# Expert matmuls of a routed layer: two half-width column strips against one full-length pass, with the weight layout that goes with each

## The chip, the cores and the metric

The kernel runs on one core of one Trainium2 chip, in one launch. The time is device microseconds of that core from the first to the last of its work; three runs of the kernel before gave 1113.38, 1116.0 and 1118.88 us, median 1116.0. The profiled execution is the first of them, 1113.38 us, of which the profile's span (first to last instruction) is 1111.5 us.

## The reference

One decoder layer is computed for 512 prompt tokens and 8 x 4 sample tokens together, 544 rows of width 1024, all in float32. A pooling branch and an RWKV-7 branch come first, and their merged result is added to the rows. Then comes the part that this case is about, a mixture of experts: each row picks one of 4 groups and 2 of the 8 experts in it, so 2 of 32.

```python
glog = (hf @ w_rg) + b_rg;  pg = softmax(glog) at its best group
elog = (hf @ w_re) + b_re, cut to the 8 experts of that group
tv, ti = lax.top_k(elog, 2);  pe = softmax(tv) * pg
for e in range(32):
    hid = silu(hf @ e_gate[e]) * (hf @ e_up[e])      # (rows, 256)
    y = y + comb[:, e:e + 1] * (hid @ e_down[e])     # (rows, 1024)
```

`e_gate` and `e_up` are 1024 x 256 for each expert and `e_down` is 256 x 1024, 1 MB each, so 3 MB an expert and 96 MB in all. A last stage normalises the rows again, gates a per-layer embedding with a 1024 x 1024 matrix (`w_ple_gate`), adds it and normalises.

## The kernel before

The program has two halves. `mixer` runs to about 640 us and holds both branches; `experts` holds routing, the experts and the last stage. The change touches only `experts`.

Five engines run their own instruction streams and meet at semaphores. TensorE makes the matmuls and transposes into the eight PSUM banks; VectorE and ScalarE take them out; GpSimd issues the indirect transfers (a scatter of the routing table `tabd`, and gathers of rows); SyncE issues the weight loads. The order on each engine is written out by hand, nothing is scheduled by a planner.

Work is cut into blocks of `CAP` = 64 rows. Block b is expert b for the first 32 blocks; experts with more than 64 rows would get further blocks, in multiples of `U` = 4, and with these inputs there are none: each of the three weight loads occurs 32 times. `wexp` holds four experts' weights (slot k of 4, 6144 floats a partition: gate, up, down). `load_expert` fills a slot with three transfers; the first four experts are loaded at the start of the half, and after that SyncE loads expert b + 4 when `block_ready` says that block b has made its last matmul.

TensorE's loop is `step`: `gate_up(b)`, `turn(b + 1)`, `down(b - 1)`, `turn_hidden(b)`.

- `turn` (L1746) transposes the 64 gathered rows of the next block, eight transposes, into bank 0; VectorE's `take_x` (L1607) multiplies them by the norm's gain into `xgT`.
- `gate_up` (L1755) has 64 columns of `xgT` as its stationary operand, so half of the array's 128 columns. It is cut in two strips: `s` = 0 and 1 are the first and second 128 hidden units, each a matmul of 128 gate and 128 up columns (256 moving columns), and their outputs go to partitions 0 to 63 and 64 to 127 of one bank.
- ScalarE's `sigm` (L1428) and two VectorE products (L1611, L1613, `swiglu`) make `hid`, 128 partitions x 128.
- `turn_hidden` (L1764) is one 128 x 128 transpose, ScalarE's `take_hidT` (L1432) takes it out.
- `down` (L1773) makes the 1024 output columns in two strips `q` of 512, which again go to the two halves of the partitions of one bank.
- ScalarE's `take_y` (L1439) copies 128 x 512 to `yb`, and `store_y` (L1445) writes it with two transfers to `yd` in DRAM.

Every float32 matmul shows as two MATMUL records, so 16 matmuls of `gate_up` are 32 records. A transpose shows as one.

The layout in `wexp` follows the strips: a partition's gate weights are one run of 2048 floats (8 KB, contiguous in DRAM too), then the up weights likewise, then the down weights as two runs of 1024 (hidden units p and 128 + p).

After the loop GpSimd waits until all blocks are stored and gathers each row's two expert results from `yd` (L1386). SyncE loads `w_ple_gate`, 4 MB, into the slots once `block_ready` has passed block 29.

Of the kernel before, what the change touches and what calls it, by code (L numbers as in the profile page):

```python
# [11 lines left out]
P = 128  # L12
# [1138 lines left out]
DE = 256  # L1151
# [71 lines left out]
def experts(nc, a, o, ctx, BIG, bank, kept):  # L1223
# [14 lines left out]
    yb = [BIG[:, W0 + 2048 + 512 * k:W0 + 2560 + 512 * k] for k in range(2)]  # L1238
    xgT = [BIG[:, W0 + 4096 + 512 * k:W0 + 4608 + 512 * k].rearrange("p (k t) -> p k t", k=KD) for k in range(2)]
    W1 = 5 * W8 + NTILE * D  # L1240
    sg = [BIG[:, W1 + 128 * k:W1 + 128 * k + 128] for k in range(2)]
    hid = [BIG[:, W1 + 256 + 128 * k:W1 + 384 + 128 * k] for k in range(2)]
    hidT = [BIG[:, W1 + 512 + 128 * k:W1 + 640 + 128 * k].rearrange("p (s t) -> p s t", s=2) for k in range(2)]
# [62 lines left out]
    def load_expert(sp, k, e):  # L1306
        src = lambda name: a[name][0][bass.ds(e, 1)] if not isinstance(e, int) else a[name][0][e:e + 1]
        sp.dma_start(wexp[:, k, 0:2048], src("expert_gate").rearrange("o (p k) f -> p (o k f)", k=KD)).then_inc(expert_loaded[k], 16)
        sp.dma_start(wexp[:, k, 2048:4096], src("expert_up").rearrange("o (p k) f -> p (o k f)", k=KD)).then_inc(expert_loaded[k], 16)  # L1309
        sp.dma_start(wexp[:, k, 4096:6144].rearrange("p (s m) -> p s m", s=2),  # L1310
                     src("expert_down").rearrange("o (s p) m -> p (o s) m", s=2)).then_inc(expert_loaded[k], 16)
# [34 lines left out]
    def _(pool):  # L1346
# [31 lines left out]
        pool.wait_ge(rows_stored[0], 32 * 2 * n_turns)  # L1378
        pool.wait_ge(rows_stored[1], 32 * 2 * n_turns)
# [9 lines left out]
    def _(act):  # L1389
# [33 lines left out]
        def sigm(b, x):  # L1423

            act.wait_ge(S["gate_up_ready"], b + 3)
            if not isinstance(b, int) or b:
                act.wait_ge(S["hidden_ready"], b)
            A_(sg[x], bank[2 + x][:, 0:128], ACT.Sigmoid).then_inc(S["sigmoid_ready"], 1)  # L1428

        def take_hidT(b, x):  # L1430
            act.wait_ge(S["hidden_turned"], b + 1)
            A_(hidT[x], bank[1][:, 0:128].rearrange("p (s t) -> p s t", s=2), ACT.Copy).then_inc(S["hidden_taken"], 1)  # L1432

        def take_y(b, x, turn):
# [4 lines left out]
            A_(yb[x], bank[4 + 2 * x], ACT.Copy).then_inc(S["block_taken"], 1)  # L1439

        def store_y(b, x):
            act.wait_ge(S["block_taken"], b + 1)
            dst = yd[bass.ds(b * CAP, CAP), :] if not isinstance(b, int) else yd[b * CAP:(b + 1) * CAP, :]
            for q in range(2):
                act.dma_start(dst[:, 512 * q:512 * q + 512], yb[x][64 * q:64 * q + 64]).then_inc(rows_stored[x], 16)  # L1445
# [5 lines left out]
        def step(i, k):  # L1451
# [3 lines left out]
            take_y(b - 1, (k + 1) % 2, 32 * (2 * i + (k - 1) // 2))  # L1455
# [11 lines left out]
        take_y(last_b, 1, 32 * (2 * last_turn + 1))  # L1467
# [31 lines left out]
    def _(dve):  # L1499
# [109 lines left out]
        def swiglu(b, x):  # L1609
            dve.wait_ge(S["sigmoid_ready"], b + 1)  # L1610
            v.tensor_tensor(sg[x], sg[x], bank[2 + x][:, 0:128], ALU.mult).then_inc(S["silu_ready"], 1)  # L1611
            dve.wait_ge(S["silu_ready"], b + 1)
            v.tensor_tensor(hid[x], sg[x], bank[2 + x][:, 128:256], ALU.mult).then_inc(S["hidden_ready"], 1)  # L1613
# [64 lines left out]
    def _(pe):  # L1678
# [70 lines left out]
        def gate_up(b, x, w, turn_no):  # L1749
            pe.wait_ge(S["rows_taken"], b + 1)  # L1750
            pe.wait_ge(expert_loaded[w], turn_no)
            gu = wexp[:, w, 0:4096].rearrange("p (g k f) -> p g k f", g=2, k=KD)
            for k in range(KD):
                for s in range(2):
                    last = pe.matmul(bank[2 + x][64 * s:64 * s + 64, 0:256].rearrange("p (g f) -> p g f", g=2), xgT[x][:, k, :],  # L1755
                                     gu[:, :, k, 128 * s:128 * s + 128], start=(k == 0), stop=(k == KD - 1))
            last.then_inc(S["gate_up_ready"], 1)

        def turn_hidden(b, x):
# [4 lines left out]
            pe.transpose(bank[1][:, 0:P], hid[x], ident).then_inc(S["hidden_turned"], 1)  # L1764

        def down(b, x, w, first):
# [3 lines left out]
            dn = wexp[:, w, 4096:6144].rearrange("p (s m) -> p s m", s=2)  # L1770
            for s in range(2):
                for q in range(2):
# [93 lines left out]
```

## Time and profile before

| | before |
|---|---|
| median of three runs | 1116.0 us (1113.38 to 1118.88) |
| the profiled execution | 1113.38 us |
| its span | 1111.5 us |
| TensorE busy | 902.3 us, 81% |
| TensorE weight loads | 611.0 us, 55% |
| VectorE busy | 352.9 us, 32% |
| ScalarE busy | 176.8 us, 16% |
| GpSimd busy | 140.9 us, 13% |
| moved by DMA | 175.59 MB |

Busy shares are over the whole span, and the span has stages with different limits: the mixer up to about 640 us, routing to 705, the expert loop to about 1001, the last stage to 1111.5. Times in the rows below are microseconds from the span's start.

### The profile page before, as it was taken

How to read it: one execution, taken by the hardware profiler on the slowest of the kernel's cores; microseconds unless marked ns; L12 is line 12 of the kernel's file. 1: busy time of each engine (PE TensorE's matmuls, PEld its weight loads, DVE VectorE, ACT ScalarE, POOL GpSimd, SP SyncE). 2: the span in 40 equal slices, each digit the busy share in tenths (PEclk: the TensorE clock that was granted, in tenths of full speed). 3: DMA queues.
4: the chain of work that ended last, by engine and by line, in shares of the span. 5: the costliest groups of instructions: out<-in, count | busy, mean ns of one | idle time of the engine just before them, and what ended most of it. 6: DMA issues, size and time to landing. Idle time of an engine off the chain costs nothing. (4 is left out here: it accounts for less than half of the span.)

```text
span 1111.5 us, 12519 instructions
## 1 busy us (share of the span) xinstructions
PE 902.3 (81%) x4955; PEld 611.0 (55%) x4955; DVE 352.9 (32%) x637; ACT 176.8 (16%) x325; POOL 140.9 (13%) x221
## 2 busy tenths in 40 slices
PE   3999999779769988987799984587777777881996
PEld 2878788568568876575654341354444444441441
DVE  3121830567704432414421145111111111113443
ACT  2231102300022210130001012011111101111233
POOL 0000037030121032200000003311111101003000
PEclk9999999989959999799799997799999989995999
DMA  8111122202410020127010089299999999996001
GB/s 245 57 57 57 57 76 57 63 19 78 119 31 2 1 58 20 34 66 278 7 58 1 0 321 364 58 363 389 380 387 383 378 374 380 394 381 227 16 38 42
DMA packets 77450, 175.59 MB, mean 158 GB/s; under 512 B 7963, under 2 KB 48263, under 8 KB 69014
## 3 DMA queue, kind: packets, MB, share of 16 engines
q1 hardware_dynamic: 66653, 144.66, 35.9%
q0 software_dynamic: 5632, 21.92, 6.8%
q10 hardware_dynamic: 5120, 8.39, 2.2%
q8 instruction: 32, 0.52, 0.2%
q14 instruction: 13, 0.10, 0.0%
HBM read 159.44 MB, written 19.89 MB: 161 GB/s over the span
## 5 line engine op out<-in xcount | busy, mean ns | idle before, releaser
L914 PE MATMUL PB<-hT,ring 128*128 128x272 f32 x1088 | 258.8, 400 | 0.0
L914 PEld LDWEIGHTS PB<-hT,ring 128*128 128x128 f32 x1088 | 210.2, 194 | 45.5 <-DVE pooled L815 0.3
L1755 PE MATMUL PB<-wexp,BIG 128*64 128x256 f32 x1024 | 133.3, 419 | 59.9 <-DMA wexp<-in_expert_down 58.9
L1755 PEld LDWEIGHTS PB<-wexp,BIG 128*64 128x64 f32 x1024 | 85.0, 151 | 99.6 <-issue 41.7
L1611 DVE TENSOR_TENSOR BIG<-BIG,PB 128x128 f32<-128x128 f32 x32 | 9.2, 288 | 244.4 <-ACT BIG L1428 244.4
L1815 PE MATMUL PQ<-wexp,mhT 128*128 128x512 f32 (+1 forms) x160 | 70.8, 603 | 0.0
L914 PE MATMUL PB<-pooled,ring 128*128 128x272 f32 x256 | 62.7, 405 | 9.9 <-DVE pooled L823 9.5
L1146 PE MATMUL PQ<-ARBK,merged 128*128 128x512 f32 (+1 forms) x160 | 69.1, 593 | 1.6 <-DVE merged L830 1.6
L1773 PE MATMUL PQ<-wexp,BIG 128*64 128x512 f32 x256 | 62.0, 604 | 0.7 <-ACT BIG L1432 0.7
L914 PEld LDWEIGHTS PB<-pooled,ring 128*128 128x128 f32 x256 | 50.2, 197 | 21.6 <-DVE pooled L823 10.2
L1746 PE MATMUL PB<-cst,mhT 64*128 64x64 f32 x256 | 35.1, 278 | 25.9 <-DMA mhT<-hd,idxc 25.9
L1746 PEld LDWEIGHTS PB<-cst,mhT 64*128 64x128 f32 x256 | 30.7, 200 | 38.7 <-issue 38.7
L1146 PEld LDWEIGHTS PQ<-ARBK,merged 128*128 128x128 f32 (+1 forms) x160 | 27.7, 174 | 42.5 <-issue 40.5
L1815 PEld LDWEIGHTS PQ<-wexp,mhT 128*128 128x128 f32 (+1 forms) x160 | 28.2, 179 | 40.4 <-issue 40.3
L1428 ACT ACTIVATE BIG<-PB 128x128 f32<-128x128 f32 x32 | 8.9, 278 | 170.8 <-PE PB L1755 170.8
L1439 ACT ACTIVATE BIG<-PQ 128x512 f32<-128x512 f32 x32 | 19.1, 597 | 86.3 <-PE PQ L1773 80.6
L1375 POOL DMA_INDIRECT mhT<-hd,idxc x32 | 29.2, 914 | 25.4 <-POOL idxc L1372 25.4
L1372 POOL COPY idxc<-idxT 64x1 uint32 x32 | 5.8, 181 | 198.0 <-PE PB L1746 195.4
L1607 DVE TENSOR_TENSOR BIG<-PB,gffn 128x512 f32<-128x512 f32 x32 | 22.1, 691 | 24.7 <-PE PB L1746 24.1
L1773 PEld LDWEIGHTS PQ<-wexp,BIG 128*64 128x64 f32 x256 | 15.7, 136 | 21.2 <-issue 18.2
L1805 PE MATMUL PB<-cst,wexp 128*128 128x128 f32 (+1 forms) x40 | 7.3, 338 | 24.1 <-DVE wexp L1646 19.8
L745 DVE TENSOR_TENSOR BIG<-BIG 128x1 f32<-128x1 f32 (+30 forms) x31 | 23.1, 746 | 11.1 <-DMA BIG<-mmd 10.2
(360 smaller groups left out, 957.9 us busy)
## 6 DMA issues: line engine op xcount, KB each, us to landing
wexp<-in_expert_gate SPq DMA_DIRECT2D x32, 1024.0 KB, 15.2
wexp<-in_expert_up SPq DMA_DIRECT2D x32, 1024.0 KB, 18.5
wexp<-in_expert_down SPq DMA_DIRECT2D x32, 1024.0 KB, 21.1
ring<-in_w_in SPq DMA_DIRECT2D x34, 512.0 KB, 4.2
yd<-BIG ACTq DMA_DIRECT2D x64, 128.0 KB, 7.3
BIG<-in_x_prompt SPq DMA_DIRECT2D x8, 512.0 KB, 11.5
ARBK<-in_w_out SPq DMA_DIRECT2D x1, 4096.0 KB, 13.7
wexp<-in_w_ple_gate SPq DMA_DIRECT2D x1, 4096.0 KB, 13.1
```

What stands on the lines that cost most here:

```text
L745: link(v.tensor_tensor(tm, XTi[:, 0:t, 0:t], MT[:, 0:t, t].unsqueeze(1).to_broadcast([P, t, t]), ALU.mult))
L914: last = pe.matmul(PB[n % 2][:, h, 0:HT], w, x[:, h * HT:(h + 1) * HT], start=(k == 0), stop=(k == len(ops) - 1))
L1146: last = pe.matmul(bank[4 + g % 4][0:r, :], merged[:, k, n * P:n * P + r], WO[:, k, 512 * q:512 * q + 512], start=(k == 0), stop=(k == KD ...
L1375: pool.indirect_dma_start(xg[x], None, hd, bass.IndirectOffsetOnAxis(ap=idxc[:, x:x + 1], axis=0)).then_inc(rows_gathered[x], 16)
L1428: A_(sg[x], bank[2 + x][:, 0:128], ACT.Sigmoid).then_inc(S["sigmoid_ready"], 1)
L1439: A_(yb[x], bank[4 + 2 * x], ACT.Copy).then_inc(S["block_taken"], 1)
L1607: v.tensor_tensor(xgT[x], bank[0].rearrange("p (k t) -> p k t", k=KD), bc(gffn[:, :].unsqueeze(2), P, KD, CAP), ALU.mult).then_inc(S["rows ...
L1611: v.tensor_tensor(sg[x], sg[x], bank[2 + x][:, 0:128], ALU.mult).then_inc(S["silu_ready"], 1)
L1746: last = pe.transpose(bank[0][:, k * CAP:(k + 1) * CAP], xg[w][:, k:D:KD], ident[0:CAP, 0:CAP])
L1755: last = pe.matmul(bank[2 + x][64 * s:64 * s + 64, 0:256].rearrange("p (g f) -> p g f", g=2), xgT[x][:, k, :], gu[:, :, k, 128 * s:128 * s ...
L1773: last = pe.matmul(bank[4 + 2 * x][64 * q:64 * q + 64, :], hidT[x][:, s, :], dn[:, s, 512 * q:512 * q + 512], start=(s == 0), stop=(s == 1))
L1815: last = pe.matmul(bank[4 + g % 4][0:r, :], hT[:, k, n * P:n * P + r], WG[:, k, 512 * (g % 2):512 * (g % 2) + 512], start=(k == 0), stop=( ...
```

## The change

`gate_up` no longer makes strips: one matmul per 128-row slice k of the contraction has the same 64 stationary columns and 512 moving columns, 256 of gate and 256 of up, into partitions 0 to 63 of the same bank. `down` makes its two 512-column results into two banks (`4 + 2x` and `5 + 2x`), each on partitions 0 to 63. So everything between them is 64 partitions by twice the length: the sigmoid and the two products are 64 x 256, `turn_hidden` is two transposes of 64 x 128, `take_y` is two copies of 64 x 512, and `store_y` is one transfer of 64 rows of 4 KB.

The weight layout changes with it. Slice k of gate and slice k of up lie side by side, so each of these two transfers writes eight runs of 256 floats (1 KB) per partition, 2 KB apart. The down weights are one run of 2048 floats per partition (hidden units 2p and 2p + 1), and `turn_hidden` takes every second column to match. No wait, queue or load order is changed otherwise; the semaphore counts for the stores are halved with the transfers.

```diff
@@ -1235,12 +1235,12 @@
...
     W0 = NTILE * D
-    yb = [BIG[:, W0 + 2048 + 512 * k:W0 + 2560 + 512 * k] for k in range(2)]
+    yb = [BIG[0:64, W0 + 2048 + 1024 * k:W0 + 3072 + 1024 * k] for k in range(2)]
     xgT = [BIG[:, W0 + 4096 + 512 * k:W0 + 4608 + 512 * k].rearrange("p (k t) -> p k t", k=KD) for k in range(2)]
     W1 = 5 * W8 + NTILE * D
-    sg = [BIG[:, W1 + 128 * k:W1 + 128 * k + 128] for k in range(2)]
-    hid = [BIG[:, W1 + 256 + 128 * k:W1 + 384 + 128 * k] for k in range(2)]
-    hidT = [BIG[:, W1 + 512 + 128 * k:W1 + 640 + 128 * k].rearrange("p (s t) -> p s t", s=2) for k in range(2)]
+    sg = [BIG[0:64, W1 + 256 * k:W1 + 256 * k + 256] for k in range(2)]
+    hid = [BIG[0:64, W1 + 512 + 256 * k:W1 + 768 + 256 * k] for k in range(2)]
+    hidT = [BIG[:, W1 + 1024 + 128 * k:W1 + 1152 + 128 * k].rearrange("p (k t) -> p k t", k=2) for k in range(2)]
     pin, wproj = emb_views(BIG)
...
@@ -1304,11 +1304,12 @@
...
     def load_expert(sp, k, e):
+        gu = wexp[:, k, 0:4096].rearrange("p (k q f) -> p k q f", k=KD, q=2)
         src = lambda name: a[name][0][bass.ds(e, 1)] if not isinstance(e, int) else a[name][0][e:e + 1]
-        sp.dma_start(wexp[:, k, 0:2048], src("expert_gate").rearrange("o (p k) f -> p (o k f)", k=KD)).then_inc(expert_loaded[k], 16)
-        sp.dma_start(wexp[:, k, 2048:4096], src("expert_up").rearrange("o (p k) f -> p (o k f)", k=KD)).then_inc(expert_loaded[k], 16)
-        sp.dma_start(wexp[:, k, 4096:6144].rearrange("p (s m) -> p s m", s=2),
-                     src("expert_down").rearrange("o (s p) m -> p (o s) m", s=2)).then_inc(expert_loaded[k], 16)
+        sp.dma_start(gu[:, :, 0, :], src("expert_gate").rearrange("o (p k) f -> p (o k) f", k=KD)).then_inc(expert_loaded[k], 16)
+        sp.dma_start(gu[:, :, 1, :], src("expert_up").rearrange("o (p k) f -> p (o k) f", k=KD)).then_inc(expert_loaded[k], 16)
+        sp.dma_start(wexp[:, k, 4096:6144].rearrange("p (k m) -> p k m", k=2),
+                     src("expert_down").rearrange("o (p k) m -> p (o k) m", k=2)).then_inc(expert_loaded[k], 16)
 
...
@@ -1375,8 +1376,8 @@
...
         pool.wait_ge(S["unused_rows_filled"], 16)
-        pool.wait_ge(rows_stored[0], 32 * 2 * n_turns)
-        pool.wait_ge(rows_stored[1], 32 * 2 * n_turns)
+        pool.wait_ge(rows_stored[0], 16 * 2 * n_turns)
+        pool.wait_ge(rows_stored[1], 16 * 2 * n_turns)
         pool.nop().then_inc(S["gather_may_start"], 1)
...
@@ -1425,24 +1426,23 @@
...
                 act.wait_ge(S["hidden_ready"], b)
-            A_(sg[x], bank[2 + x][:, 0:128], ACT.Sigmoid).then_inc(S["sigmoid_ready"], 1)
+            A_(sg[x], bank[2 + x][0:64, 0:DE], ACT.Sigmoid).then_inc(S["sigmoid_ready"], 1)
 
...
             act.wait_ge(S["hidden_turned"], b + 1)
-            A_(hidT[x], bank[1][:, 0:128].rearrange("p (s t) -> p s t", s=2), ACT.Copy).then_inc(S["hidden_taken"], 1)
+            A_(hidT[x], bank[1][:, 0:128].rearrange("p (k t) -> p k t", k=2), ACT.Copy).then_inc(S["hidden_taken"], 1)
 
...
                 act.wait_ge(rows_stored[x], turn)
-            A_(yb[x], bank[4 + 2 * x], ACT.Copy).then_inc(S["block_taken"], 1)
+            A_(yb[x][:, 0:512], bank[4 + 2 * x][0:64, :], ACT.Copy)
+            A_(yb[x][:, 512:1024], bank[5 + 2 * x][0:64, :], ACT.Copy).then_inc(S["block_taken"], 1)
 
...
             act.wait_ge(S["block_taken"], b + 1)
-            dst = yd[bass.ds(b * CAP, CAP), :] if not isinstance(b, int) else yd[b * CAP:(b + 1) * CAP, :]
-            for q in range(2):
-                act.dma_start(dst[:, 512 * q:512 * q + 512], yb[x][64 * q:64 * q + 64]).then_inc(rows_stored[x], 16)
+            act.dma_start(yd[bass.ds(b * CAP, CAP), :] if not isinstance(b, int) else yd[b * CAP:(b + 1) * CAP, :], yb[x]).then_inc(rows_stored[x], 16)
 
...
@@ -1452,7 +1452,7 @@
...
 
-            take_y(b - 1, (k + 1) % 2, 32 * (2 * i + (k - 1) // 2))
+            take_y(b - 1, (k + 1) % 2, 16 * (2 * i + (k - 1) // 2))
             take_hidT(b, k % 2)
...
@@ -1464,7 +1464,7 @@
...
         last_b = U * last_turn + (U - 1)
-        take_y(last_b, 1, 32 * (2 * last_turn + 1))
+        take_y(last_b, 1, 16 * (2 * last_turn + 1))
         store_y(last_b, 1)
...
@@ -1608,9 +1608,9 @@
...
             dve.wait_ge(S["sigmoid_ready"], b + 1)
-            v.tensor_tensor(sg[x], sg[x], bank[2 + x][:, 0:128], ALU.mult).then_inc(S["silu_ready"], 1)
+            v.tensor_tensor(sg[x], sg[x], bank[2 + x][0:64, 0:DE], ALU.mult).then_inc(S["silu_ready"], 1)
             dve.wait_ge(S["silu_ready"], b + 1)
-            v.tensor_tensor(hid[x], sg[x], bank[2 + x][:, 128:256], ALU.mult).then_inc(S["hidden_ready"], 1)
+            v.tensor_tensor(hid[x], sg[x], bank[2 + x][0:64, DE:2 * DE], ALU.mult).then_inc(S["hidden_ready"], 1)
 
...
@@ -1749,28 +1749,28 @@
...
             pe.wait_ge(expert_loaded[w], turn_no)
-            gu = wexp[:, w, 0:4096].rearrange("p (g k f) -> p g k f", g=2, k=KD)
+            gu = wexp[:, w, 0:4096].rearrange("p (k f) -> p k f", k=KD)
             for k in range(KD):
-                for s in range(2):
-                    last = pe.matmul(bank[2 + x][64 * s:64 * s + 64, 0:256].rearrange("p (g f) -> p g f", g=2), xgT[x][:, k, :],
-                                     gu[:, :, k, 128 * s:128 * s + 128], start=(k == 0), stop=(k == KD - 1))
+                last = pe.matmul(bank[2 + x][0:CAP, :], xgT[x][:, k, :], gu[:, k, :], start=(k == 0), stop=(k == KD - 1))
             last.then_inc(S["gate_up_ready"], 1)
-
+            
         def turn_hidden(b, x):
...
             pe.nop().then_inc(S["hidden_may_turn"], 1)
-            pe.transpose(bank[1][:, 0:P], hid[x], ident).then_inc(S["hidden_turned"], 1)
+            for k in range(2):
+                last = pe.transpose(bank[1][:, k * CAP:(k + 1) * CAP], hid[x][:, k:DE:2], ident[0:CAP, 0:CAP])
+            last.then_inc(S["hidden_turned"], 1)
 
...
                 pe.wait_ge(S["block_taken"], b - 1)
-            dn = wexp[:, w, 4096:6144].rearrange("p (s m) -> p s m", s=2)
-            for s in range(2):
-                for q in range(2):
-                    last = pe.matmul(bank[4 + 2 * x][64 * q:64 * q + 64, :], hidT[x][:, s, :], dn[:, s, 512 * q:512 * q + 512], start=(s == 0), stop=(s == 1))
+            dn = wexp[:, w, 4096:6144].rearrange("p (k m) -> p k m", k=2)
+            for q in range(2):
+                for k in range(2):
+                    last = pe.matmul(bank[4 + 2 * x + q][0:CAP, :], hidT[x][:, k, :], dn[:, k, 512 * q:512 * q + 512], start=(k == 0), stop=(k == 1))
             last.then_inc(S["block_ready"], 1)
...

```

TensorE's instructions from the first block on, before; PB holds banks 0 to 3, PQ banks 4 to 7, and the shapes are partitions x columns of the output:

```order
L1755 MATMUL PB<-wexp,BIG 64x256 x16
L1746 MATMUL PB<-cst,mhT 128x64 x8
L1773 MATMUL PQ<-wexp,BIG 64x512 x4
L1764 MATMUL PB<-cst,BIG 128x128
L1755 MATMUL PB<-wexp,BIG 64x256 x16
```

The same place after it (L1755 is now L1754, L1764 is L1763):

```order
L1754 MATMUL PB<-wexp,BIG 64x512 x8
L1746 MATMUL PB<-cst,mhT 128x64 x8
L1773 MATMUL PQ<-wexp,BIG 64x512 x4
L1763 MATMUL PB<-cst,BIG 128x64 x2
L1754 MATMUL PB<-wexp,BIG 64x512 x8
```

Nothing moves past anything else; eight matmuls of 512 columns stand where sixteen of 256 stood, and two transposes for one.

SyncE's first instructions of the half, before; the shapes are those of the side with more pieces:

```order
L1316 DMA hd<-BIG 128x1024 x4
L1316 DMA hd<-BIG 32x1024
L1308 DMA wexp<-in_expert_gate 128x2048
L1309 DMA wexp<-in_expert_up 128x2048
L1310 DMA wexp<-in_expert_down 128x2x1024
```

And after it:

```order
L1317 DMA hd<-BIG 128x1024 x4
L1317 DMA hd<-BIG 32x1024
L1309 DMA wexp<-in_expert_gate 128x8x256
L1310 DMA wexp<-in_expert_up 128x8x256
L1311 DMA wexp<-in_expert_down 128x2048
```

Gate and up now come in eight pieces a partition, down in one instead of two; the order of the queue is the same.

## Rows read from the trace of the kernel before

**Rows 1.** Waits from 703 to 1010: who waited for whom, us, times, longest.
```profile
PE PB L1755 <- DMA wexp<-in_expert_down: 58.9, 28, 3.1
```
**Rows 2.** Timeline of TensorE: start, length, line, records, and idle before in brackets.
```profile
707.03 5.41 PE L1755 MATMUL PB<-wexp,BIG 128*64 128x256 f32 x32 [0.78 <-DVE BIG L1607]
...
715.40 3.67 PE L1755 MATMUL PB<-wexp,BIG 128*64 128x256 f32 x32 [0.21 <-DVE BIG L1607]
...
722.15 3.67 PE L1755 MATMUL PB<-wexp,BIG 128*64 128x256 f32 x32
...
728.91 3.67 PE L1755 MATMUL PB<-wexp,BIG 128*64 128x256 f32 x32
...
992.96 3.67 PE L1755 MATMUL PB<-wexp,BIG 128*64 128x256 f32 x32 [1.29 <-DMA wexp<-in_expert_down]
...
999.28 1.94 PE L1773 MATMUL PQ<-wexp,BIG 128*64 128x512 f32 x8 [0.67 <-ACT BIG L1432]
```
**Rows 3.** The chain that ended last, in order of time: start, length, what.
```profile
722.22 3.60 PE PB L1755 x32
725.83 1.03 PE PB L1746 x8
726.85 1.87 PE PQ L1773 x8
...
1046.43 13.73 PE PQ L1815 x32
```
**Rows 4.** Windows: busy us of each engine, clock, DMA share, GB/s.
```profile
10.00:20.00 10.00, 2.43 (x10) 1.93 (x11) 5.02 (x11) 4.27 (x8) 0.00 (x0) 1.00 1.09 261
60.00:140.00 80.00, 77.41 (x337) 62.47 (x336) 36.69 (x40) 16.83 (x25) 0.00 (x0) 1.00 0.20 60
660.00:670.00 10.00, 9.43 (x29) 4.55 (x27) 5.13 (x25) 4.38 (x8) 0.00 (x0) 1.00 1.02 425
690.00:695.00 5.00, 0.00 (x0) 0.00 (x0) 0.00 (x0) 0.00 (x0) 3.78 (x5) 0.50 0.48 112
736.64:984.84 248.20, 191.51 (x1274) 111.19 (x1275) 32.91 (x78) 27.13 (x78) 25.09 (x46) 0.94 1.02 384
```
**Rows 5.** Groups by line and shape: count, busy us, mean ns, idle before.
```profile
L1815 PE MATMUL PQ<-wexp,mhT 128*32 128x512 f32 x32 | 13.9, 593 | 0.0
```
**Rows 6.** The page, DMA packets by size.
```profile
DMA packets 77450, 175.59 MB, mean 158 GB/s; under 512 B 7963, under 2 KB 48263, under 8 KB 69014
```
**Rows 7.** Lines of single sources: count, min/median/max ns.
```profile
L1394 ACT ACTIVATE BIG<-PQ x5: 224/378/384, 650.9 to 660.8; 128x256 f32<-128x256 f32 x4, 128x64 f32<-128x64 f32 x1
L1428 ACT ACTIVATE BIG<-PB x32: 277/278/278, 713.8 to 996.7; 128x128 f32<-128x128 f32 x32
L1569 DVE TENSOR_TENSOR rt<-rt,cst x1: 427/427/427, 674.3 to 674.3; 128x256 f32<-128x256 f32 x1
L1611 DVE TENSOR_TENSOR BIG<-BIG,PB x32: 286/288/289, 714.1 to 997.0; 128x128 f32<-128x128 f32 x32
```
**Rows 8.** DMA issues: line, engine, count, KB each, median us to landing.
```profile
wexp<-in_expert_down SPq DMA_DIRECT2D x32, 1024.0 KB, 21.1
tabd<-ints POOLq DMA_INDIRECT x10, 4.4
```
**Rows 9.** Timeline of GpSimd around the start of the loop.
```profile
694.82 0.86 POOL L1359 DMA_INDIRECT tabd<-ints  x1 [0.30 <-issue]
697.09 0.57 POOL L1361 DMA_DIRECT2D idxT<-tabd  x1 [1.40 <-DMA tabd<-ints]
```
**Rows 10.** Timeline of all engines behind the loop.
```profile
991.45 0.36 SPq L1336 DMA_DIRECT2D wexp<-in_w_ple_gate  x1
...
1004.86 0.60 ACT L1439 ACTIVATE BIG<-PQ 128x512 f32<-128x512 f32 x1 [5.63 <-DMA yd<-BIG]
1005.63 1.13 ACTq L1445 DMA_DIRECT2D yd<-BIG  x2
1009.34 0.98 POOL L1386 DMA_INDIRECT BIG<-yd,ints  x1 [53.25 <-DMA yd<-BIG]
```

## The prediction, made before the changed kernel ran
> **What bounds the kernel now.** I read the waits of the expert loop first. TensorE's `gate_up` waits for the down weights, 58.9 us over 28 of the 32 blocks [rows 1]; nothing else in the loop costs it more than its start-up. The window over the steady part of the loop then shows the transfers full: share 1.02, 384 GB/s, while TensorE is busy 191.5 of 248.2 us at a mean clock of 0.94 [rows 4]. So the loop from about 735 to 993 goes at the pace of the weights, and TensorE has slack. How much is in TensorE's timeline: the starts of `gate_up` at 715.40, 722.15 and 728.91, where the weights are already in, are 6.76 us apart; from block 1 (715.40) to block 31 (992.96) there are 30 steps in 277.56 us, 9.25 us each on the mean [rows 2]. The steady window begins with block 4's `gate_up` and ends at block 30's, 26 steps of 9.5 us [rows 4]. TensorE's slack there is 2.8 us a step. The question is whether the change adds more than that to TensorE, and what it does to the transfers.
>
> **TensorE, one step.** The chain shows the parts of an unstalled step: `gate_up` 3.60, `turn` 1.03, `down` 1.87 [rows 3]; the hidden transpose has the rest of 6.76, 0.26.
> How long does a pass of 512 columns take? `w_ple_gate`'s stage makes 32 such records one after the other in 13.73 us, 0.429 each [rows 3]. The same line with only 32 stationary columns, fewer than the 64 here, has 32 records in 13.9 us, 0.434 each [rows 5]: a narrow stationary operand streams no faster. In `gate_up` before, 32 records of 256 columns take 3.60 us, 0.1125 each. Half of 0.429 would be 0.2145 for 256 columns alone, so two strips do run at once, and 16 pairs are 16 x 0.2145 = 3.43 us, plus 0.17 between this group and the next. After the change there are 8 matmuls, 16 records of 512 columns and no second strip: 16 x 0.429 = 6.86. The group grows by 3.43 us. `down` has 8 records of 512 columns in pairs now, 4 x 0.429 = 1.72 and 0.15 around them; unpaired it is 8 x 0.429 = 3.43, so 1.72 more. The hidden transposes are two for one; eight of the same form take 1.03 us in `turn` [rows 3], 0.13 each, and I take 0.11 more (0 to 0.26).
> Step after: 6.76 + 3.43 + 1.72 + 0.11 = 12.02 us. That is more than 9.5. TensorE becomes the bound unless the transfers get still slower.
>
> **The transfers, one step.** Gate and up now land in pieces of 1 KB, where a partition had 8 KB in one piece; the packet count agrees with the old form, since 77450 less 69014 = 8436 packets have 8 KB or more, and 64 loads x 128 partitions are 8192 [rows 6]. No row has 1 KB pieces in bulk, so I bound them. From below: the prefetch of the first experts moves 425 GB/s at share 1.02, 417 at a share of one [rows 4]. From above: `w_in` comes in 512-byte pieces (128 columns of it are taken at a time), and 60 GB/s at a share of 0.20 is 300 GB/s [rows 4]; the worst window with such loads, in a mix of small ones, has 261 at 1.09, 239 [rows 4]. An estimate between: an engine takes 19.7 ns for 512 bytes at 417/16 GB/s and 27.3 ns at 300/16, so 7.6 ns more for a piece; 1 KB is then 39.3 + 7.6 = 46.9 ns, 349 GB/s. The 2.1 MB of gate and up go from 5.0 us to 6.0, and the loop's 9.5 us to 10.5 a step. At 300 GB/s it is 7.0, 11.5 a step; at 239 it is 8.8, 13.3. I take 10.5, the value that uses both ends' rows; it stays under 12.02, and so costs nothing in the steady loop. A load is issued when `down(b)` ends and wanted at `gate_up(b + 4)`, two steps and a transpose later, 24 us; it landed in 21.1 before in a queue that was never empty [rows 8], and will find an emptier one.
> The Trainium skill ("DMA: Bandwidth & Descriptors", Specifications) has transfers at line rate from pieces of 512 bytes on. By that the 1 KB pieces would cost nothing at all; the window with `w_in`, at 300 against 417 GB/s, does not bear it out here, and only the term for the prefetch below hangs on it: the sum would be 2 us lower.
>
> **The sum, against the profiled execution (1113.4 us).**
> a. Prefetch. Four experts are loaded during routing, and the transfers run down between 690 and 695 [rows 4]. 8.4 MB of gate and up at 349 instead of 417 GB/s are 3.9 us more. What follows is GpSimd's scatter, whose last piece is issued at 694.82 and let `idxT` load at 697.09, 2.3 us on, while the median under full queues is 4.4 [rows 8, 9]. I take +2.1 (0 to 3.9).
> b. Block 0. Its `gate_up` grows by 3.43. It runs 5.41 us instead of 3.67 [rows 2], since TensorE stood still before it, at a granted clock of 0.50 (1.2 of 2.4 GHz) [rows 4]; that loss of 1.7 stays and is in both. Its swiglu is exposed, as there is no `down` beside it: the sigmoid goes from 0.278 (128 x 128) to about 0.378 (a 128 x 256 copy), each product from 0.288 to 0.427 [rows 7], together 0.38. With the transposes +3.9.
> c. Thirty steps from block 1 to block 31: 30 x 12.02 = 360.6 instead of 277.6, +83.0. All other work of a step hides under it: between the end of `gate_up(b)` and `turn_hidden(b)` now lie 1.03 + 3.6 us for 1.6 us of swiglu, and the two copies of `take_y` (0.6 each) have the 7 us of the next `gate_up`. Gone with the idle time is the clock's dip; it cost nothing before, as the weights set the pace.
> d. From the start of block 31 to the last `down`: 8.3 us before (992.96 to 1001.22) [rows 2]; +3.43 for `gate_up`, +1.72 twice, +0.11, and +0.6 for the second copy ahead of `take_hidT`, +7.6.
> e. Behind the loop. Before, `w_ple_gate` (4 MB, issued at 991.45) held up a store of `yb`; the last copy waited 5.63 us for it and began at 1004.86, 3.6 after the last matmul's end [rows 2, 10]. Now that load goes out about 16 us before the last matmul ends and is in by then, so the copy follows 0.2 behind: -3.4. A second copy costs 0.6, one DMA issue fewer saves 0.6. I take -3.4 (-3.5 to 0). The rest, from 1009.34 on, is the same work.
> Sum: 2.1 + 3.9 + 83.0 + 7.6 - 3.4 = +93.2, so 1206.6 us. The median of the runs shown is 2.6 above the profiled one; half of that offset gives 1208, my forecast. With a, the hidden transposes and e at their ends the likeliest case goes from 1200 to 1216.
>
> **Rivals.**
> 1. The transfers stay the bound. If 1 KB pieces go at the 239 GB/s of the worst window, an expert takes 13.3 us. Loading of expert 4 begins near 733, so expert 31 is in at 733 + 28 x 13.3 = 1105; 18 us of `gate_up`, `down` and copies end the loop near 1123 against 1001, +122, and e falls away or not: 1232 to 1236. For it: the 1.02 share, which leaves nothing spare. Against it: that window is a mix with many transfers far below 512 bytes, the pure one gives 300 GB/s, and that is 11.5 a step, under TensorE's. It needs less than about 280 GB/s. Chance 0.08.
> 2. The gaps between groups vanish. Each group of a step before has 0.15 to 0.17 us that its passes do not explain. If those belong to the change between split and whole array, they go for `gate_up` and `down`: 11.7 a step, 30 x 0.32 = 9.6 less, 1198. Against it: `turn` and the hidden transpose, which keep their form, stand between the groups in either kernel, and each of the four has such a gap. Chance 0.12. The Trainium skill ("TensorEngine Tiling (Array Packing)", Key Properties) says that changing the tiling mode drains TensorE; by it the new kernel would change mode less often and this rival would hold, and the gaps of 0.15 to 0.17 us in the trace agree with a drain without telling which pair of groups causes it.
> 3. The other side: not slower. If a pass with 64 stationary columns streamed its 512 columns in half the time of the 128-column one, TensorE would stay at 6.8 us a step and the transfers would remain the bound at 9.5; with 1 KB pieces at the bulk rate and e gone (the load jam stays then, 0) it would be 1113, and with fewer packets for down and the stores a microsecond less, 1112. It decides where TensorE's step stays under 9.5. Against it: the records with 32 stationary columns take 0.434 each [rows 5]. Chance 0.02.
> 4. The step grows, but only to the transfers' 10.5, because a pass of 512 columns beside a 64-column load is nearer 0.36 us than 0.43: 1113.4 + 30 x (10.5 - 9.25) + 8 = 1159. Nothing in the rows has such a rate. Chance 0.03.
>
> **How the numbers follow.** Forecast 0.75, rivals 0.08, 0.12, 0.02, 0.03. The range of 8 in 10 takes in rival 2 and ends above the forecast's own top: 1193 to 1220. A difference under 0.5% (5.6 us) could not be told from none with these runs. Faster by more: 0.01. Within: 0.02. Slower: 0.97.
>
> **What would show it.** In the new profile: waits of `gate_up` for weights gone but for a start-up; starts of `gate_up` 12.0 us apart all through; 16 records in about 7.0 us; TensorE's clock 1.00 through the loop; DMA share in the loop about 0.88 at 305 GB/s; packets near 128,600; the last copy of `yb` right behind the last matmul. The prediction is wrong if `gate_up` still waits for `in_expert_up` or `in_expert_down` in most steps (rival 1), or if a step takes 11.7 (rival 2) or stays below 10.

## The result: 1208.9 us, 8.3% slower

Over four runs each, run in turn on one chip, the changed kernel has a median of 1208.94 us (1207.95 to 1209.25) and the kernel before 1115.12 (1113.38 to 1118.88). The ratio is 1.0828, with a 95% interval from 1.0805 to 1.0853. The forecast was 1208, the range 1193 to 1220. The profiled execution of the changed kernel took 1207.95 us, its span is 1206.1.

The page of the changed kernel, its busy times, the span in 40 slices (of 30.2 us here), packets and DMA issues:

```profile
PE 1056.6 (88%) x4475; PEld 617.6 (51%) x4475; DVE 358.3 (30%) x637; ACT 195.1 (16%) x357; POOL 140.5 (12%) x221
...
PE   3999999599599799959997649999999999994897
...
PEclk9999999899599988979999869999999999997899
DMA  8112121031300202160105935988888898857101
...
DMA packets 128135, 175.56 MB, mean 146 GB/s; under 512 B 7450, under 2 KB 113286, under 8 KB 123797
...
wexp<-in_expert_down SPq DMA_DIRECT2D x32, 1024.0 KB, 10.8
```

In the expert loop (slices 26 to 35) TensorE is at 9 and the transfers are mostly at 8; before, it was the transfers that were full there [rows 4]. The bytes are nearly the same (175.56 MB against 175.59), in 128135 packets against 77450 [rows 6]. The down weights land 10.8 us after their issue, where it was 21.1 before [rows 8], and they are wanted about 23 us after it.

TensorE's timeline, from the first block and at the end of the loop (start, length, line, records, idle before in brackets), to be set beside [rows 2]:

```profile
709.88 8.49 PE L1754 MATMUL PB<-wexp,BIG 128*64 128x512 f32 x16 [0.79 <-DVE BIG L1607]
...
721.68 8.78 PE L1754 MATMUL PB<-wexp,BIG 128*64 128x512 f32 x16
...
735.37 7.08 PE L1754 MATMUL PB<-wexp,BIG 128*64 128x512 f32 x16
742.38 1.09 PE L1746 MATMUL PB<-cst,mhT 64*128 64x64 f32 x8
743.40 3.65 PE L1773 MATMUL PQ<-wexp,BIG 128*64 128x512 f32 x8
746.98 0.45 PE L1763 MATMUL PB<-cst,BIG 64*128 64x64 f32 x2
747.36 7.08 PE L1754 MATMUL PB<-wexp,BIG 128*64 128x512 f32 x16
...
1083.17 7.08 PE L1754 MATMUL PB<-wexp,BIG 128*64 128x512 f32 x16
...
1095.10 3.65 PE L1773 MATMUL PQ<-wexp,BIG 128*64 128x512 f32 x8 [1.03 <-ACT BIG L1433]
```

From one start of `gate_up` to the next it is 11.99 us (735.37 to 747.36) with no wait in between, and so to the end. `gate_up` has 7.01 of it (735.37 to 742.38), `turn` 1.02, `down` 3.58, the hidden transposes 0.38. The window over the middle of the loop (busy times, clock, DMA share, GB/s) says the same:

```profile
745.00:965.00 220.00, 220.00 (x623) 80.39 (x622) 25.69 (x54) 30.25 (x75) 20.14 (x37) 1.00 0.88 304
```

Here is where the 94.6 us between the two spans lie, by these starts and by the rows ahead of the prediction. The half with the experts began 2.3 us later, for no reason of the change: its code ahead of that is the same, and SyncE's first transfer of the half starts at 644.76 against 642.46. (In the profiles of the experiments below it starts anywhere from 642.81 to 649.04, under either kernel.) From there to the first `turn` it took 0.6 more. Block 0 took 3.4 more (11.80 from `gate_up` to `gate_up` against 8.37). Block 1 to block 31 took 361.49 against 277.56, 83.9 more, and the end of the loop 15.58 against 8.26, 7.3 more. From the last matmul to the first gather it is 5.23 us against 8.12, 2.9 less. The last stage takes 102.1 in both.

### The profile page after: what moved, and what is told of

The parts are those of the page before. It is cut to its first block and busy times, and to the rows that moved or that the text cites. A ratio compares the mean times of both kernels' runs of the same rounds, so it can differ in the third digit from the quotient of the medians.

```text
span 1206.1 us, 11503 instructions
## 1 busy us (share of the span) xinstructions
PE 1056.6 (88%) x4475; PEld 617.6 (51%) x4475; DVE 358.3 (30%) x637; ACT 195.1 (16%) x357; POOL 140.5 (12%) x221
## 2 busy tenths in 40 slices
DMA packets 128135, 175.56 MB, mean 146 GB/s; under 512 B 7450, under 2 KB 113286, under 8 KB 123797
## 5 line engine op out<-in xcount | busy, mean ns | idle before, releaser
L1754 PE MATMUL PB<-wexp,BIG 128*64 128x512 f32 x512 | 229.7, 602 | 0.9 <-DVE BIG L1607 0.8
L1754 PEld LDWEIGHTS PB<-wexp,BIG 128*64 128x64 f32 x512 | 68.2, 138 | 136.5 <-issue 133.3
L1773 PE MATMUL PQ<-wexp,BIG 128*64 128x512 f32 x256 | 116.7, 598 | 1.0 <-ACT BIG L1433 1.0
L1611 DVE TENSOR_TENSOR BIG<-BIG,PB 64x256 f32<-64x256 f32 x32 | 13.2, 413 | 335.3 <-ACT BIG L1429 335.3
L1773 PEld LDWEIGHTS PQ<-wexp,BIG 128*64 128x64 f32 x256 | 32.5, 136 | 59.9 <-issue 56.7
L1429 ACT ACTIVATE BIG<-PB 64x256 f32<-64x256 f32 x32 | 12.1, 377 | 192.7 <-PE PB L1754 192.7
L1440 ACT ACTIVATE BIG<-PQ 64x512 f32<-64x512 f32 x32 | 18.9, 591 | 134.2 <-PE PQ L1773 134.2
## 6 DMA issues: line engine op xcount, KB each, us to landing
wexp<-in_expert_down SPq DMA_DIRECT2D x32, 1024.0 KB, 10.8
```

The costliest lines, as they stand in the source:

```text
L1429: A_(sg[x], bank[2 + x][0:64, 0:DE], ACT.Sigmoid).then_inc(S["sigmoid_ready"], 1)
L1440: A_(yb[x][:, 0:512], bank[4 + 2 * x][0:64, :], ACT.Copy)
L1611: v.tensor_tensor(sg[x], sg[x], bank[2 + x][0:64, 0:DE], ALU.mult).then_inc(S["silu_ready"], 1)
L1754: last = pe.matmul(bank[2 + x][0:CAP, :], xgT[x][:, k, :], gu[:, k, :], start=(k == 0), stop=(k == KD - 1))
L1773: last = pe.matmul(bank[4 + 2 * x + q][0:CAP, :], hidT[x][:, k, :], dn[:, k, 512 * q:512 * q + 512], start=(k == 0), stop=(k == 1))
```

## The experiments

Each is given against the kernel before in runs of the same chip.

### The two parts of the change, each alone

`gate_alone` makes one 512-column pass of `gate_up` and keeps `down` in two strips, with gate and up in whole runs of 8 KB (its loads and its copies and stores behind `down` are left out here; they are those of the kernel before, but for the down weights, which stay in one run):

```diff
 # from the changed kernel
-                last = pe.matmul(bank[2 + x][0:CAP, :], xgT[x][:, k, :], gu[:, k, :], ...)
+                last = pe.matmul(bank[2 + x][0:CAP, :].rearrange("p (g f) -> p g f", g=2), xgT[x][:, k, :], gu[:, :, k, :], ...)
...
-            for q in range(2):
-                for k in range(2):
-                    last = pe.matmul(bank[4 + 2 * x + q][0:CAP, :], hidT[x][:, k, :], ...)
+            for k in range(2):
+                for q in range(2):
+                    last = pe.matmul(bank[4 + 2 * x][64 * q:64 * q + 64, :], hidT[x][:, k, :], ...)
```

> One part of the change: gate_up in one 512-column pass, down in two strips as before, gate and up in pieces of 8 KB. Theory (time of a step is the larger of TensorE's sum and the transfers' 9.5): TensorE 6.76 + 3.43 + 0.11 = 10.30 us, so +31 over thirty steps, +3.5 at either end, +1.7 for the slow clock in block 1, about -2 behind the loop: 1150 to 1155 us. Rival (the two parts cost in proportion to the passes they add, two thirds of 93): 1177.

Measured: 1151.42 us (1149.20 to 1153.61), ratio 1.0305 (1.0284 to 1.0327). Its timeline of TensorE:

```profile
732.39 7.08 PE L1754 MATMUL PB<-wexp,BIG 128*64 128x512 f32 x16
739.40 1.09 PE L1746 MATMUL PB<-cst,mhT 64*128 64x64 f32 x8
740.43 1.94 PE L1773 MATMUL PQ<-wexp,BIG 128*64 128x512 f32 x8
742.29 0.45 PE L1763 MATMUL PB<-cst,BIG 64*128 64x64 f32 x2
```

The next `gate_up` starts at 742.67, so a step is 10.28 us; 10.30 was expected. That is above the transfers' 9.5, and `gate_up` has no wait for weights left. The slow clock that the expectation wanted in block 1 was not there (7.08 us).

`down_alone` is the other part, from the kernel before:

```diff
-            for s in range(2):
-                for q in range(2):
-                    last = pe.matmul(bank[4 + 2 * x][64 * q:64 * q + 64, :], hidT[x][:, s, :], ...)
+            for q in range(2):
+                for s in range(2):
+                    last = pe.matmul(bank[4 + 2 * x + q][0:CAP, :], hidT[x][:, s, :], ...)
...
-            A_(yb[x], bank[4 + 2 * x], ACT.Copy).then_inc(S["block_taken"], 1)
+            A_(yb[x][:, 0:512], bank[4 + 2 * x][0:64, :], ACT.Copy)
+            A_(yb[x][:, 512:1024], bank[5 + 2 * x][0:64, :], ACT.Copy).then_inc(S["block_taken"], 1)
```

> The other part alone: down into two banks without strips, two copies and one store a block; gate_up, the hidden transpose and all loads as in the kernel before. Theory (the larger of the two sums): TensorE 6.76 + 1.72 = 8.48 us stays under the transfers' 9.5, so the steps do not grow; +1.7 before the first refill, +4.0 behind block 31, up to 3 back in the stores: 1116 to 1121 us. Rival (in proportion to the passes added, a third of 93): 1146.

Measured: 1122.53 us (1121.23 to 1125.38), ratio 1.0055 (1.0037 to 1.0073): 6.7 us slower, 1.5 beyond the top of what was expected, and far from the rival's 1146. Its timeline shows what was left out:

```profile
746.02 3.67 PE L1754 MATMUL PB<-wexp,BIG 128*64 128x256 f32 x32
...
754.49 3.67 PE L1754 MATMUL PB<-wexp,BIG 128*64 128x256 f32 x32
...
763.88 3.67 PE L1754 MATMUL PB<-wexp,BIG 128*64 128x256 f32 x32 [0.85 <-DMA wexp<-in_expert_down]
...
995.25 3.67 PE L1754 MATMUL PB<-wexp,BIG 128*64 128x256 f32 x32
1003.71 3.67 PE L1754 MATMUL PB<-wexp,BIG 128*64 128x256 f32 x32
```

TensorE's own step is 8.47 us. The transfers' step is 9.5 on the mean, but the first refilled blocks and the last three find their weights in, and there the 8.47 decide (8.46 from 995.25 to 1003.71, where the kernel before has steps near 8.1 and 8.2). From the first `gate_up` to block 31 it is 291.5 us against 285.9. Of these 5.6 us more, 4.2 are there at block 4 (33.8 us after block 0 against 29.6), where 1.7 had been expected, and 1.4 come after it; behind the start of block 31 the profile is 1.3 us longer (119.8 against 118.5). The mean of a stage is not the limit of each of its steps.

So the parts cost 34 and 7 us alone (1151.4 and 1122.5 against 1117.3 and 1115.9), which adds up to 41, and 94 in one kernel (1208.9 against 1115.1). The first 2.8 of TensorE's 5.2 us a step fill the slack under the transfers; only what lies above it is paid.

### The weight layout under the kernel before

`pieces_1k` keeps the strips and takes only the new layout of gate and up:

```diff
-        sp.dma_start(wexp[:, k, 0:2048], src("expert_gate").rearrange("o (p k) f -> p (o k f)", k=KD)).then_inc(...)
+        sp.dma_start(wexp[:, k, 0:4096].rearrange("p (k g f) -> p k g f", k=KD, g=2)[:, :, 0, :], src("expert_gate").rearrange("o (p k) f -> p (o k) f", k=KD)).then_inc(...)
 # up likewise at g = 1
```

> The kernel before, strips and all, with only the weight layout of gate and up changed: each lands in eight pieces of 1 KB a partition instead of one of 8 KB. TensorE's step stays 6.76 us, so the transfers stay the bound and their price shows in the time. Theory (a fixed cost of 7.6 ns a piece and engine): a step of 10.4 to 10.5 us where it was 9.5, over 28 loads 25 to 29 us more, 1140 to 1144 us, about 347 GB/s in the loop. Rival (line rate from pieces of 512 bytes on): 1115, no change, 384 GB/s.

Measured: 1143.06 us (1140.15 to 1144.39), ratio 1.0232 (1.0206 to 1.0257). `pieces_512` halves the pieces once more, gate and up alternating every 128 floats:

> The same with sixteen pieces of 512 bytes a partition for gate and up. Theory (fixed cost a piece): a step of 11.5 us, 28 x 2.0 = 56 more, about 1171 us and 318 GB/s in the loop. If the worst window of the kernel before (239 GB/s) is what such pieces give: a step of 13.3, about 1221. Rival (line rate from 512 bytes on): 1115.

Measured: 1176.37 us (1175.07 to 1180.74), ratio 1.0546 (1.0515 to 1.0576). The same window of the loop, in the kernel before:

```profile
745.00:965.00 220.00, 168.55 (x1117) 98.54 (x1117) 28.13 (x67) 23.23 (x67) 24.00 (x44) 0.93 1.02 381
```

in `pieces_1k`:

```profile
745.00:965.00 220.00, 170.13 (x1041) 97.45 (x1039) 26.61 (x63) 21.91 (x63) 22.91 (x42) 0.87 1.07 351
```

and in `pieces_512`:

```profile
745.00:965.00 220.00, 150.22 (x924) 85.02 (x922) 24.07 (x57) 19.05 (x55) 19.81 (x37) 0.84 1.02 311
```

With the transfers full in all three, the rate is 351 and 311 GB/s against 381 with gate and up in whole runs of 8 KB. From block 4 to block 31 a step is 10.29 and 11.57 us against 9.49. That is 0.80 us for 112 more pieces on each of the 16 DMA engines, 7.1 ns each, and 2.08 us for 240, 8.7 ns; the prediction had 7.6. Line rate from pieces of 512 bytes on is what the Trainium skill states ("DMA: Bandwidth & Descriptors", Specifications); these runs do not agree with it: with gate and up in pieces of 512 bytes the loop moves 18% less a second than with whole runs (311 against 381 GB/s), with pieces of 1 KB 8% less.

The price of a piece is a mean, and where the time goes is not shown. In the loop of `pieces_1k` SyncE is held for 4 to 6 us at the issue of the up weights and for about 4 us at that of the down weights, where each takes 0.38 us in the kernel before; and the steps of `pieces_512` are not even but alternate between about 14 and about 10 us. The share of the DMA engines stays at 1.02 or more, so they are not seen to run dry meanwhile; but a fixed cost in each piece and a cost in handing the pieces over are not told apart by these runs.

Another reading is odd and stays open. The page of `pieces_512` counts 77449 packets, as many as the kernel before, and that of `pieces_1k` 134794, so a packet there is not a piece; why the 1 KB pieces are counted singly and the 512-byte ones are not, no row tells.

### The layout under the changed kernel

`whole_runs` gives the changed kernel gate and up in runs of 8 KB; `changed_512` gives it pieces of 512 bytes (not shown; its matmul takes the moving operand in four runs of 128).

```diff
 # whole_runs, from the changed kernel: the loads of the kernel before, and
-                last = pe.matmul(bank[2 + x][0:CAP, :], xgT[x][:, k, :], gu[:, k, :], ...)
+                last = pe.matmul(bank[2 + x][0:CAP, :].rearrange("p (g f) -> p g f", g=2), xgT[x][:, k, :], gu[:, :, k, :], ...)
```

> The changed kernel with gate and up again in one piece of 8 KB a partition; the matmul of 512 columns takes its moving operand in two runs of 256. Theory (TensorE is the bound, the layout is hidden): steps stay 12.0 us, only the prefetch gains, 1207 to 1209 us, the share of the transfers falls from 0.88 to about 0.81. Rival (the transfers of the changed kernel cost time inside the loop): 1190 or less.

> The changed kernel with gate and up in sixteen pieces of 512 bytes a partition instead of eight of 1 KB. Theory (a step costs the larger of TensorE's 11.99 us and the transfers' own time, which the strips' kernel with such pieces shows as about 11.6): still TensorE, steps 12.0, share of the transfers 0.95 or more, 1209 to 1213 us. Rival (the two get in each other's way before they meet): steps of 12.3 or more, 1218 us and up.

Measured: `whole_runs` 1207.16 us (1205.61 to 1209.63), ratio 1.0817 (1.0791 to 1.0842); `changed_512` 1210.81 (1206.61 to 1216.60), ratio 1.0837 (1.0796 to 1.0878). The two intervals and that of the changed kernel, 1.0805 to 1.0853, overlap: no difference that these runs can tell. The window of `whole_runs`, then that of `changed_512`:

```profile
745.00:965.00 220.00, 220.00 (x624) 80.50 (x623) 25.69 (x54) 30.25 (x75) 19.55 (x36) 1.00 0.81 304
```

```profile
745.00:965.00 220.00, 220.00 (x628) 80.72 (x626) 26.00 (x55) 29.40 (x73) 19.56 (x36) 1.00 0.98 305
```

Share 0.81, 0.88 and 0.98 for the same rate of 304 to 305 GB/s, and in all three TensorE is never idle and a step is 11.99 us. In the loop the layout that costs 26 and 59 us under the strips is hidden, up to a share of 0.98, under TensorE's longer step.

Ahead of the loop it is not. There GpSimd's load of `idxT` waits for the last piece of the scatter, beside the prefetch of the first experts (the changed kernel's timeline, then the wait in `changed_512`):

```profile
697.13 0.86 POOL L1360 DMA_INDIRECT tabd<-ints  x1 [0.30 <-issue]
700.02 0.57 POOL L1362 DMA_DIRECT2D idxT<-tabd  x1 [2.03 <-DMA tabd<-ints]
```

```profile
POOL idxT L1362 <- DMA tabd<-ints: 5.3, 1, 5.3
```

From the one issue to the other it is 2.3 us in every profile with gate and up in whole runs (the kernel before [rows 9], `whole_runs`, `gate_alone`, `down_alone`, and the two attempts further down), 2.9 to 3.8 in the four with 1 KB pieces (the changed kernel 2.9, `groups_joined` 3.2, `kept_busy` 3.7, `pieces_1k` 3.8) and 6.0 and 6.2 in the two with 512 bytes. So the layout costs the changed kernel 0.6 us in its own profile, up to 1.5 in others of the same layout, and 3.9 with 512-byte pieces; the totals cannot tell such differences.

### The gaps between TensorE's groups

Each group of a step has about 0.15 us beyond its passes. `groups_joined` puts `down(b - 1)` ahead of `turn(b + 1)`, so that groups with 128 contraction rows meet, and those with 64:

```diff
+            down(b - 1, (k + 1) % 2, k - 1, first)
             if more:
                 turn(b + 1, (k + 1) % 2, (k + 1) % U, 16 * (i + (k + 1) // U + 1))
-            down(b - 1, (k + 1) % 2, k - 1, first)
```

> The changed kernel with down(b - 1) ahead of turn(b + 1) in TensorE's step, so that the two groups with 128 contraction rows stand side by side, and so do the two with 64. Theory (the 0.15 us between groups belong to the change between 128 and 64 rows): gate_up to down and turn to the hidden transposes lose their gap, 0.3 us a step; but take_x (0.69) then has only 0.38 us of transposes to hide under, about 0.45 us of wait a step; net +0.1 to +0.2 a step, 1212 to 1215 us. Rival (every group pays its gap whatever its neighbour): +0.45 a step, 1222 us, and 7.0 us from gate_up to down.

Measured: 1221.81 us (1220.26 to 1222.51), ratio 1.0941 (1.0906 to 1.0976). TensorE's timeline:

```profile
762.22 7.08 PE L1754 MATMUL PB<-wexp,BIG 128*64 128x512 f32 x16 [0.64 <-DVE BIG L1607]
769.13 3.60 PE L1773 MATMUL PQ<-wexp,BIG 128*64 128x512 f32 x8
772.66 1.09 PE L1746 MATMUL PB<-cst,mhT 64*128 64x64 f32 x8
773.60 0.40 PE L1763 MATMUL PB<-cst,BIG 64*128 64x64 f32 x2
774.71 7.08 PE L1754 MATMUL PB<-wexp,BIG 128*64 128x512 f32 x16 [0.71 <-DVE BIG L1607]
```

The total is the rival's, and so is the price of a step, but the gaps are the theory's. From `gate_up` to `turn` it is 10.44 us (762.22 to 772.66), where `gate_up` and `down` had 7.01 + 3.58 = 10.59 in the changed kernel: 0.15 less, one whole gap. Their 24 records of 0.429 us are 10.30, so one gap is left in the pair where there had been two. From `turn` to the hidden transposes it is 0.94 instead of 1.02 us, and these are 0.40 long instead of 0.45, together 0.13 less. So a gap of about 0.15 us belongs to the change from the one kind of group (128 contraction rows, 64 stationary columns) to the other (64 rows, 128 columns), and between two groups of the same kind there is none. In the kernel before, `down` has 1.87 us for 1.72 of passes ahead of a hidden transpose with 128 rows as well and 128 columns, so a change of the columns alone seems to cost as much; no run tests it.

What the theory had too small is the wait for `take_x`. It starts 0.28 us after the first hidden transpose, takes 0.69, and `gate_up` starts 0.14 behind it; of these 1.11 us the transposes cover 0.40, so 0.63 to 0.71 stay idle a step, where 0.45 was expected. A step is 12.41 to 12.49 us, 12.45 on the mean, 0.45 more. The Trainium skill's drain on a change of tiling mode ("TensorEngine Tiling (Array Packing)", Key Properties) agrees with the gap of 0.15 us at such a change and with none where the kind stays.

### The clock at the start of the loop

The two first `gate_up` take 8.49 and 8.78 us instead of 7.08. `kept_busy` fills TensorE's wait for the first rows with matmuls of constants that nobody reads:

```diff
+        for _ in range(22):
+            pe.matmul(bank[7][:, 0:384], ident, cst[:, 0:384], start=True, stop=True)
```

> The changed kernel with 22 matmuls of constants (384 columns, into bank 7, read by nobody) on TensorE while it waits for the plan's rows, ahead of the first turn. Theory (the low clock after the idle time costs 1.4 us in gate_up of block 0 and 1.7 in that of block 1): both take 7.1 us, 1205 to 1207 us, granted clock 1.00 from 705 on. Rival (the two long gate_ups are not the clock's doing, but e.g. a conflict with the first gathers): no change, 1209. If the filler outlasts the wait, the loop starts late and the total hides the gain; the two durations tell all the same.

Measured: 1206.33 us (1203.73 to 1208.96), ratio 1.0815 (1.0779 to 1.0851), which by itself is no clear difference from the changed kernel. The trace is clearer:

```profile
689.13 17.12 PE L1740 MATMUL PQ<-cst 128*128 128x384 f32 x44 [8.78 <-issue]
707.51 1.07 PE L1749 MATMUL PB<-cst,mhT 64*128 64x64 f32 x8 [1.26 <-DMA mhT<-hd,idxc]
709.36 7.08 PE L1757 MATMUL PB<-wexp,BIG 128*64 128x512 f32 x16 [0.78 <-DVE BIG L1607]
...
719.74 7.08 PE L1757 MATMUL PB<-wexp,BIG 128*64 128x512 f32 x16
...
731.73 7.08 PE L1757 MATMUL PB<-wexp,BIG 128*64 128x512 f32 x16
```

From block 0 to block 2 it is 22.37 us against 25.49, 3.1 less, as expected, and the filler was over before the rows came. The clock is at 1.00 in every 5 us window from 705 to 730. The windows of the changed kernel show the clock itself:

```profile
705.00:710.00 5.00, 1.23 (x9) 1.08 (x10) 0.69 (x1) 0.00 (x0) 2.60 (x7) 0.50 0.43 118
710.00:715.00 5.00, 5.00 (x9) 1.53 (x10) 0.00 (x0) 0.00 (x0) 1.91 (x3) 0.72 0.46 146
715.00:720.00 5.00, 4.40 (x16) 1.78 (x14) 0.00 (x0) 1.53 (x2) 0.18 (x1) 1.00 0.00 0
720.00:725.00 5.00, 3.75 (x8) 1.47 (x9) 1.43 (x3) 0.41 (x2) 0.91 (x1) 0.80 0.20 56
725.00:730.00 5.00, 5.00 (x11) 1.33 (x9) 0.00 (x0) 0.00 (x0) 0.00 (x0) 0.86 0.00 0
```

It rises from 0.50 (1.2 GHz) to 1.00 in block 0 and is at 0.50 again from 723 to 726. TensorE had then been at work in block 1 for over a microsecond; before that it had stood for 1.8 us behind eight short transposes. This fall is not there in every profile: in `whole_runs`, `gate_alone` and `changed_512`, which have no filler, block 1 takes 7.08 us too. So `kept_busy` shows that the long `gate_up` of block 0 is the clock's doing after the idle time; that the filler also prevents the second fall is not shown. What block 0 loses differs as well: its `gate_up` takes 8.49 to 9.02 us in these profiles and 10.09 in `groups_joined`.

### Two attempts on the kernel before

`down_run` brings the down weights in one run of 8 KB, with strips that take every second column of gate and up (`gu[:, :, k, s:DE:2]`):

> The kernel before with the down weights in one piece of 8 KB a partition (hidden units 2p and 2p + 1) and strips that take every second column of gate and up. Theory (7.6 ns a piece, 128 pieces fewer a block): 0.06 us a step, 1 to 2 us faster, 1113 to 1114; a moving operand with a step of two columns streams as fast. Rival (the step halves the rate of gate_up's passes): TensorE 10.2 us a step, 1145 to 1150 us.

Measured: 1115.55 us (1111.20 to 1119.07), ratio 0.9993 (0.9975 to 1.0010). Neither the 1 to 2 us nor their absence can be told. The step of two columns is nearly free: 388 ns a record in the median against 379 before, 3.85 us a `gate_up` against 3.67, hidden under the transfers.

`late_gate` issues the 4 MB of `w_ple_gate` only when all results are stored:

```diff
-        sp.wait_ge(S["block_ready"], U * last_turn + 2)
+        sp.wait_ge(rows_stored[0], 32 * 2 * n_turns)
+        sp.wait_ge(rows_stored[1], 32 * 2 * n_turns)
         sp.dma_start(WG, a["w_ple_gate"][0]...)
```

> The kernel before with the 4 MB load of w_ple_gate issued only when all blocks' results are stored, so that it no longer runs beside the last stores. Theory (that load held the store of block 29 and so the last copy by 3.6 us): the copy follows the last matmul at once, the gathers start 3.4 us sooner but now share the queues with the load, which gives back 1 to 3 us; the weights are in some 13 us after the issue, ahead of the gate's matmuls. 1113 to 1116 us against about 1116. Rival (the store was late because of the last expert's load, not of w_ple_gate): the copy still waits 5 us, and the time does not fall.

Measured: 1122.25 us (1120.32 to 1125.31), ratio 1.0056 (1.0035 to 1.0077), slower. Timeline behind the loop:

```profile
1002.78 0.60 ACT L1440 ACTIVATE BIG<-PQ 128x512 f32<-128x512 f32 x1 [2.04 <-PE PQ L1774]
...
1006.53 0.35 SPq L1337 DMA_DIRECT2D wexp<-in_w_ple_gate  x1
...
1007.26 0.98 POOL L1387 DMA_INDIRECT BIG<-yd,ints  x1 [46.89 <-DMA yd<-BIG]
...
1020.50 1.28 DVE L1638 SCALAR_TENSOR_TENSOR BIG<-BIG,rt 128x1024 f32<-128x1024 f32 x1 [21.40 <-DMA BIG<-yd,ints]
```

The first half of the theory holds: without that load the copy follows the last matmul at once, where it had waited 5.63 us for the store [rows 10], and the last expert's load is the same in both. From the start of block 31 to the first gather it is 12.8 us instead of 16.4. The second half was far too small: the first gathered rows are used 13.2 us after their issue, where the kernel before needs 4.5, because the gather now goes beside the load. From the first gather to the end of the span it is 111.5 us, 9.4 more than the 102.2 of the kernel before. The load's place ahead of the end costs 3.6 us and saves these 9.4.

No version here beats the kernel before.

## Why the prediction was right, point by point

The mechanism is the predicted one; three small terms (a, b and the clock within c) were off.

- The bound and the slack: right. The waits for the weights are gone, a step is TensorE's own time, and it is 11.99 us where 12.02 was predicted. That the slack must be used up first is shown by the two parts alone.
- The doubling of both groups: `gate_up` grew by 3.41 us (3.60 to 7.01; 3.43 predicted), `down` by 1.71 (1.72), the hidden transposes by 0.12 (0.11). `gate_alone` and `down_alone` show each growth alone.
- The transfers' price: right in kind and size. The estimate of 349 GB/s for 1 KB pieces met 351, and the 10.5 us a step met 10.29; for 512 bytes 11.5 met 11.57, as a mean over uneven steps. In the changed kernel the share was 0.88, as predicted.
- Term a, the prefetch: +2.1 predicted. The last piece of the scatter to `idxT`'s load took 2.9 us against 2.3, so +0.6, and 0.9 to 1.5 in the other profiles with this layout: the path was right, the size too large. In the sum this was made up by 2.3 us of delay that lay ahead of the experts and had nothing to do with the change, which is luck.
- Term b, block 0: +3.9 predicted, 3.4 measured. Its `gate_up` lost 1.4 to the clock, not the 1.7 taken over from before, and the added transpose hid under the wait for `take_x` (0.51 us from the first hidden transpose to the next `gate_up` in both kernels).
- Term c: +83.0 predicted, +83.9 measured. Missed in it is the second fall of the clock, 1.7 us in block 1, which the kernel before does not have. The prediction said that the dips end with the idle time; the first idle time of the loop remains.
- Term d: +7.6 predicted, +7.3 measured.
- Term e: -3.4 predicted, -2.9 measured, and its cause, `w_ple_gate` in the way of a store, is shown by `late_gate`.
- Rival 1 (transfers bound), rival 3 (half-time passes) and rival 4 (passes near 0.36 us) fell: no wait for weights, and 16 records in 7.01 us. Rival 2 (the gaps go) fell for this kernel: 7.01 is 16 x 0.429 and 0.15. A gap does belong to a change of the kind of group, as `groups_joined` shows, but this kernel changes it four times a step, so every gap is still there.

The predicted terms add up to 93.2, the measured ones to 92.3 without the 2.3 us of delay. The errors of a, b and the clock are 1.5, 0.5 and 1.7 us and partly cancel, so that the median came within 1 us of the forecast is partly luck, and says less than the terms themselves. One sum of the prediction is off: its 1200 to 1216 are the ends around 1206.6; around the forecast of 1208 the same terms give about 1202 to 1218.

## What to carry to other kernels

Work out each engine's own time for one step of a pipelined loop, from unstalled rows, and set it against the transfers' own time; a change is free until it has used the slack and is paid in full above it, so parts measured alone (34 and 7 us) do not add up to the whole (94). In these traces a record of 512 float32 columns takes 0.43 us with 32, 64 or 128 stationary columns, so two matmuls at once on the two halves of the array are worth their awkward layouts where TensorE is near its limit. When a stage moves from one bound to another, look again at costs that the old bound had shown or hidden: the 1 KB pieces cost 26 us under the strips and nothing in the loop of the new kernel, but 0.6 to 1.5 us ahead of it.

## What was not expected of the hardware

- A strided moving operand (every second float32 column) streams with 388 ns a record against 379.
- TensorE's granted clock fell a second time, at 723, 15 us after work had begun (707.99), shortly after 1.8 us of idle; in some profiles of the same loop it did not.
- A gather of 128 rows beside a 4 MB load has its rows in use after 13.2 us instead of 4.5.
- Changing from a group with 128 contraction rows and 64 stationary columns to one with 64 and 128 costs about 0.15 us; two groups of the same kind follow each other without it.
- A small scatter beside the weights' prefetch holds up the transfer that waits for it by 2.3 us with pieces of 8 KB, 2.9 to 3.8 with 1 KB and 6.0 to 6.2 with 512 bytes.
